# Slots for raw weight units opened at units 24, 27, 42 and 76

### What is the reference?

```python
h = rmsnorm(x, g_mix); z = h @ w_in                       # u, q, k, v, forget logits
o_fox  = fox_attention(q, k_all, v_all, c_q, c_all)       # forgetting attention, with cached keys for the sample
o_pool = pool_mixer(u, pool_hist, w_pool, pool_scale)     # trailing means minus the token
x = x + concat([o_pool, o_fox]) @ w_o
mk, mv = memory_kv(mem, g_mkv, w_mk, w_mv)
x = x + attention(rmsnorm(x, g_xq) @ w_mq, mk, mv) @ w_mo # memory cross-attention, 256 tokens
up = rmsnorm(x, g_ffn) @ w_up                             # a | b, 2816 columns each
x = x + (silu(causal_conv3(a)) * b) @ w_down
y = rmsnorm(x, g_final)
```

### What does the change do?

Raw slots open at four points instead of two: 11 from unit 24, 13 from unit 27, 17 from unit 42 (15 before) and 19 from unit 76 (as before). They lie over constants, the end of `x_lo`, `decay_s` and other data; units 24 and 27 get waits for the last readers of these.

```diff
-RAW_SLOTS = {0: 8, 42: 15, 76: 19}
+RAW_SLOTS = {0: 8, 24: 11, 27: 13, 42: 17, 76: 19}
 HI_SLOTS = {0: 7, 36: 9, 66: 11}
-RAW_FROM, RAW_MORE = list(RAW_SLOTS)[1:]
+RAW_CST, RAW_KEYS, RAW_FROM, RAW_MORE = list(RAW_SLOTS)[1:]
...
-        here[0] = room
-        more_raw(RAW_SLOTS[0], RAW_SLOTS[0] + 4)
-        w_hi += [place(f"w_hi{s}", [P, 1024], F32R) for s in range(HI_SLOTS[0], HI_SLOTS[HI_FROM])]
         here[0] = -(-(at["cst"] + 4 * CST["mean"].start) // 32) * 32
-        more_raw(RAW_SLOTS[0] + 4, RAW_SLOTS[0] + 6)
+        more_raw(RAW_SLOTS[0], RAW_SLOTS[0] + 2)
...
         here[0] = end_a - 4 * 1024
+        more_raw(RAW_SLOTS[0] + 2, RAW_SLOTS[RAW_CST])
+        here[0] = at["decay_s"]
+        more_raw(RAW_SLOTS[RAW_CST], RAW_SLOTS[RAW_KEYS])
+        w_hi += [place(f"w_hi{s}", [P, 1024], F32R) for s in range(HI_SLOTS[0], HI_SLOTS[HI_FROM])]
+        here[0] = room
+        more_raw(RAW_SLOTS[RAW_KEYS], RAW_SLOTS[RAW_KEYS] + 2)
+        here[0] = at["mk_own"] + 8 * 1024
+        more_raw(RAW_SLOTS[RAW_KEYS] + 2, RAW_SLOTS[RAW_FROM])
         here[0] = at["mk_own"]
         more_raw(RAW_SLOTS[RAW_FROM], RAW_SLOTS[RAW_MORE])
...
             for n in range(5, NU):
                 if raw_before(n) >= 0:
                     sp.wait_ge(weight_used, raw_before(n) + 1)
+                if n == RAW_CST:
+                    sp.wait_ge(diff_done, 1)
+                    sp.wait_ge(picks_ready, 1)
+                    sp.wait_ge(small_lo_ready, 2)
+                if n == RAW_KEYS:
+                    sp.wait_ge(weight_used, used("ck", 0))
+                    sp.wait_ge(k_own_ready, PAIRS)
                 if n == RAW_FROM:
                     sp.wait_ge(sc_exp, HEADS)
                     sp.wait_ge(early_stored, 16 * 4)
```

More of the change, by code:

```diff
@@ L394, in build @@
         assert here[0] <= end_v and at["mv_lo"] + 4 * MT * D <= at["w_raw%d" % (RAW_SLOTS[0] - 1)]
-        here[0] = room
-        more_raw(RAW_SLOTS[0], RAW_SLOTS[0] + 4)
-        w_hi += [place(f"w_hi{s}", [P, 1024], F32R) for s in range(HI_SLOTS[0], HI_SLOTS[HI_FROM])]
         here[0] = -(-(at["cst"] + 4 * CST["mean"].start) // 32) * 32
-        more_raw(RAW_SLOTS[0] + 4, RAW_SLOTS[0] + 6)
+        more_raw(RAW_SLOTS[0], RAW_SLOTS[0] + 2)
         assert here[0] <= at["cst"] + 4 * CST["conv_w"].start
         here[0] = end_a - 4 * 1024
+        assert here[0] >= at["pts_new"] + 4 * HEADS * MS_
+        more_raw(RAW_SLOTS[0] + 2, RAW_SLOTS[RAW_CST])
+        assert here[0] <= end_a, (here[0], end_a)
+        here[0] = at["decay_s"]
+        more_raw(RAW_SLOTS[RAW_CST], RAW_SLOTS[RAW_KEYS])
+        assert here[0] <= at["k_own"]
+        w_hi += [place(f"w_hi{s}", [P, 1024], F32R) for s in range(HI_SLOTS[0], HI_SLOTS[HI_FROM])]
+        here[0] = room
+        more_raw(RAW_SLOTS[RAW_KEYS], RAW_SLOTS[RAW_KEYS] + 2)
+        assert here[0] <= at["decay_s"]
+        here[0] = at["mk_own"] + 8 * 1024
         assert here[0] >= at["mos_tok"] + 4 * MEM
-        more_raw(RAW_SLOTS[0] + 6, RAW_SLOTS[RAW_FROM])
-        assert here[0] <= end_a, (here[0], end_a)
+        more_raw(RAW_SLOTS[RAW_KEYS] + 2, RAW_SLOTS[RAW_FROM])
+        assert here[0] <= end_a - 4 * 1024
         here[0] = at["mk_own"]
         more_raw(RAW_SLOTS[RAW_FROM], RAW_SLOTS[RAW_MORE])
-        assert here[0] <= end_a - 4 * 1024
         here[0] = at["mq_tok"]
```

### Where does the old version spend its time?

One profiled execution on the slowest core, in us unless ns is written; L12 is line 12 of the kernel. 1 busy time (PEld: TensorE's weight loads), 2 busy tenths in 40 slices (PEclk: granted clock), 3 DMA queues, 4 the chain that ended last, 5 costly groups with the idle time before them and its releaser, 6 DMA issues.

```text
span 317.3 us, 5526 instructions; the slowest of 8 cores (310.3 to 317.3 us)
## 1 busy us (share of the span) xinstructions
PE 295.4 (93%) x1708; PEld 209.2 (66%) x1708; DVE 217.4 (69%) x327; ACT 191.0 (60%) x300; POOL 38.1 (12%) x66
## 2 busy tenths in 40 slices
PE   5799999999999899999999989999999999988970
PEld 3577787998888688785656765655555555664530
DVE  0688197896845546409887359979978767677880
ACT  1787185645553556528785748698585547484342
POOL 3021000451581112100000000000000000000000
PEclk9599999999999799999999999999999999999997
DMA  6999812068579549349999997999999999999201
GB/s 125 315 328 300 276 68 66 21 183 246 171 235 302 180 177 285 121 168 313 308 343 338 343 279 288 301 307 329 341 330 332 309 306 311 333 337 348 103 0 39
DMA packets 22380, 77.78 MB, mean 245 GB/s; under 512 B 2861, under 2 KB 3005, under 8 KB 22224
## 3 DMA queue, kind: packets, MB, share of 16 engines
q1 hardware_dynamic: 21328, 75.07, 74.4%
q0 software_dynamic: 1024, 2.36, 2.2%
HBM read 75.46 MB, written 1.96 MB: 244 GB/s over the span
## 4 chain that ended last, share of the span: by engine, by line
PE 68%; DVE 9%; DMA 8%; ACT 5%; issue 5%; SPq 3%; DVEq 0%; ACTq 0%
PE ps L629 28%; PE ps L630 15%; DMA w_raw<-stream 8%; PE ps L623 5%; DVE w_lo L1468 4%; PE ps L683 4%; PE ps L686 3%; PE ps L700 3%; SPq L537 3%; ACT w_hi L1163 2%; PE ps L868 1%; DVE x_own_sb L1652 1%; PE ps L847 1%; PE ps L888 1%; PE ps L816 1%
## 5 line engine op out<-in xcount | busy, mean ns | idle before, releaser
L1468 DVE TENSOR_TENSOR w_lo<-w_raw,w_hi 128x1024 fp32r<-128x1024 f32 x106 | 128.0, 1240 | 39.2 <-ACT w_hi L1163 38.1
L1163 ACT ACTIVATE w_hi<-w_raw 128x1024 fp32r<-128x1024 f32 (+1 forms) x107 | 107.5, 1043 | 25.7 <-DMA w_raw<-stream 22.5
L629 PE MATMUL ps<-w_hi,xt_hi 128*76 128x512 f32 (+1 forms) x88 | 37.3, 428 | 0.0
L629 PE MATMUL ps<-w_hi,xt_lo 128*76 128x512 f32 (+1 forms) x88 | 32.8, 377 | 0.0
L629 PE MATMUL ps<-w_lo,xt_hi 128*76 128x512 f32 (+1 forms) x88 | 25.7, 378 | 0.4 <-DVE w_lo L1468 0.4
L623 PE MATMUL ps<-w_raw,xt 128*76 128x512 f32 (+1 forms) x48 | 20.7, 556 | 0.0
L629 PEld LDWEIGHTS ps<-w_hi,xt_hi 128*76 128x76 f32 x88 | 12.7, 145 | 8.0 <-issue 2.8
L629 PEld LDWEIGHTS ps<-w_hi,xt_lo 128*76 128x76 f32 x88 | 12.7, 145 | 8.0 <-issue 2.8
L630 PE MATMUL ps<-mem_hi,w_hi 128*128 128x256 f32 x64 | 17.6, 309 | 0.0
L629 PEld LDWEIGHTS ps<-w_lo,xt_hi 128*76 128x76 f32 x88 | 12.3, 144 | 7.4 <-issue 1.1
L630 PE MATMUL ps<-x_hi,w_hi 128*128 128x288 f32 x64 | 17.1, 296 | 0.0
(11 more groups left out here) (303 smaller groups left out, 588.6 us busy)
## 6 DMA issues: line engine op xcount, KB each, us to landing
w_raw<-stream SPq DMA_DIRECT2D x133, 512.0 KB, 13.7
x_raw<-x_by_feature SPq DMA_DIRECT2D x8, 288.0 KB, 9.6
mem_raw<-mem_by_feature SPq DMA_DIRECT2D x1, 1024.0 KB, 18.2
cst<-constants SPq DMA_DIRECT2D x1, 970.0 KB, 14.6
conv_a<-a_tok POOLq DMA_DIRECT2D x5, 152.0 KB, 7.1
w_raw<-stream SPq DMA_DIRECT2D x2, 256.0 KB, 5.4
x_own_sb<-x_own POOLq DMA_DIRECT2D x1, 304.0 KB, 9.9
g_fin<-g_final POOLq DMA_DIRECT2D x1, 304.0 KB, 9.4
```

The source lines that it names most:

```text
L629: return mm(out, x, w, start=start, stop=stop, skip_group_check=shared) if moves else (mm(out, w, x, start=start, stop=stop, skip_group_ch ...
L1163: return nc.scalar.activation(out, x, ACT.Copy, scale=scale)
L1468: return nc.vector.tensor_tensor(out, x, f32(hi), ALU.subtract)
```

### How long did it take before?

| what | before |
|---|---|
| median of 3 runs | 317.37 us (316.86 to 318.3) |
| the profiled execution's own time | 318.88 us |
| its span (slowest core, 6; the cores: 310.3 to 317.3) | 317.3 us |
| PE, DVE, ACT busy | 295.4, 217.4, 191.0 us |
| DMA moved | 77.78 MB, mean 245 GB/s |
| PE waits and work on the chain that ended last | PE 68%, DVE 9%, DMA 8%, ACT 5%, issue 5%, SPq 3% |

### Faster or slower?

New time over old: 0.9944, so faster.

| | before | changed |
|---|---|---|
| median, 8 runs each | 317.94 us | 315.59 us |
| ratio, 95% interval | | 0.9944 (0.9918 to 0.9970) |
| the profiled execution's own time | 318.88 us | 316.47 us |
| its span, slowest core | 317.3 us (core 6) | 314.9 us (core 7) |
| cores, from to | 310.3 to 317.3 us | 310.6 to 314.9 us |

The change is 0.56% faster, 1.8 us by the ratio. Now and then cores of one die are slower for a whole execution, by some per cent; the ratios leave such executions out, and a single one hardly moves a median of eight or more.

What follows compares the result with a forecast made beforehand. The prediction took the late weight stream, with DMA engines full from 140 us, as the bound: 3.3 us at unit 42 plus part of 1.8 us idle, less a part for engine order, gives 3.8 us, so 313.6 us (311.0 to 316.4).

Steps and rivals of the forecast that it cites:

- The stream set the end of the kernel before: From 140 us the DMA engines are full, 325 GB/s in 260 to 290 us; starting this earlier ends the kernel earlier.
- The new gates are cheap: Units 24 to 41 go sooner; unit 24's pooling products end at 89.05 us, about when its old slot came free.
- A stream 4 to 5 us ahead: Sum of 3.3 us at unit 42 and about half to all of 1.8 us idle between 180 and 200 us.
- unit 42 starting with the last exponential: Unit 42 starts at 134.6 us, no longer behind unit 33's matmuls ending at 136.35 us: 1.7 us won.
- unit 41 no longer waiting for unit 33: Unit 41 has long landed when unit 42 starts, which saves its 1.6 us in the stream.
- less idling between 180 and 200 us: DMA engines idle 1.8 us there with 15 slots full; 17 slots should win back about half to all.
- 3.8 us of this lead become time: Of the stream's 4 to 5 us lead, 3.8 us was to shorten the kernel, after a part is given back.
- ScalarE's and VectorE's order: Near the end, their fixed order gives back a part of the 4 to 5 us lead, leaving 3.8 us.

### Why was the prediction right in direction and wrong in size?

**The stream set the end of the kernel before: right, by a little over 1 us.** With half of the late stream's bytes left out the kernel before falls from 316.62 to 315.35 us, and with 36 matmuls (8.4 us of TensorE's work) left out it doesn't fall at all, 317.01 against 316.73 us.

**The new gates are cheap: right.** The forecast was that what units 24 and 27 now wait for is done early enough. The pooling products that unit 24 waits for end at 89.3 us in the changed kernel, 89.05 before. SP waits 3.6 us for them and 3.0 us at unit 27, but no wait of TensorE between 90 and 140 us is new.

**A stream 4 to 5 us ahead: right, if anything too small.** The forecast counted 3.3 us from unit 42 starting with the last exponential (1.7 us) and unit 41 no longer waiting for unit 33 (1.6 us), and 0.9 to 1.8 us from less idling between 180 and 200 us. The bytes moved show 4.1 us of lead at 180 us, 5.4 us at 196 us and 6.8 us at 280 us. Such a figure is good to 1 or 2 us: by 180 us the kernel before had moved 41.41 MB, and without the 36 late matmuls, which come only after that, 41.88 MB, 1.4 us more. Why the lead still grows behind 196 us was not tried. The early slots need the later ones: with the early slots but only 15 from unit 42, the DMA engines idled 26% of 180 to 200 us, the lead fell from 4.2 us at 180 us to 1.8 us at 196 us, and the kernel took 316.6 us, ratio 0.9989 (0.9956 to 1.0022). Whether the later ones need the early ones isn't shown: with 8 slots up to unit 41 and 17 from unit 42, two runs took 315.59 and 315.69 us, as little as the whole change, so what the early slots add to the time can't be seen above TensorE's floor. Nor could they run further ahead: SP waits 16.5 us, to 134 us, for the last exponential before it may issue unit 42.

**3.8 us of this lead become time: wrong, and this is the step that failed.** It became 1.8 us (ratio 0.9944, 0.9918 to 0.9970), and 1.0 us if 315.59 us is set against the 316.62 us that the kernel before took in 25 later runs. The forecast let the stream's lead pass to the end, less a small part for ScalarE's and VectorE's order, and never asked how far down TensorE's own work lies. TensorE's own back-to-back work, a floor little more than 1 us below the kernel before, is the main cause of the outcome. With half of the late bytes left out, so that the stream could no longer hold anything, the changed kernel took 315.68 us and the kernel before 315.35 us, where the change itself gives 315.59. And with 36 matmuls (8.4 us) left out, the changed kernel fell to 310.62 us (ratio 0.9841, 0.9791 to 0.9891) while before stayed at 317.01: the same lead is then worth 5.3 us by the ratios and 6.4 us by the medians. So the fixed order of ScalarE and VectorE, for which the forecast took a part of the lead off, gave back 1 us or so at most (a lead of 6.5 us there, 5.3 to 6.4 us of time).

**The sign was on the rows.** In the stretch from 260 to 290 us TensorE was busy 28.66 of 30 us in the kernel before, and without a break from 200 to 260 us. An earlier stream could save at most those 1.34 us and what idles after 290 us (0.74 and 0.88 us there), 2.96 us on the slowest core and 1.90 us in the mean of the eight, and in the changed kernel 0.65 us of it is left. The 22.5 us that ScalarE waited for landings weren't a measure of it: ScalarE runs ahead of TensorE, and TensorE waited for only a small part of them. 14 of those 22.5 us went, for 1.8 us of time.

The Trainium skill, Perfetto Trace Analysis, Identifying the Most-Contended Engine, says that matmul busy time is a poor measure of nearness to the roofline and has one use the share of peak arithmetic (MFU) and the busy share of weight loads instead. Weight loads were busy for 17.85 of those 30 us before and 19.00 after the change, a room of over a third that the halved stream didn't find; for the question asked here, how much an earlier landing can save, the gaps in TensorE's timeline gave the answer. The Trainium skill, Perfetto Trace Analysis, Optimization Strategy, advises to find the gaps on the engine that one optimizes for and what each of them waits for: that is the look that was left out.

### What carries over to other kernels?

Before crediting a faster producer with its whole lead, add up the gaps of the engine that consumes it, over the stretch in which the producer limits: as long as the consumer's own work stays the same, that sum, here 2.96 us on the slowest core and 1.90 us in the mean, caps the gain whatever the lead. A stream can stand on the chain that ended last and yet have the next limit just below it, here 1.3 us (316.62 us, and 315.35 us with half of its late bytes). Slots opened early only count if the slots opened later don't fill up again: follow the lead through every later stretch where the queue is full.

### What did the runs show of the hardware?

The stream of all eight cores ran at 321 to 334 GB/s per core between 240 and 280 us in both kernels, at a DMA share of 0.99 to 1.01. The Trainium skill, HBM Reference, Specifications (TRN2), gives about 358 GB/s as a core's effective share of its memory; no core here reached that over those 40 us, and only short stretches come to it: 357 GB/s at most in a slice of 7.9 us on the changed kernel's page, and 365 GB/s in 5 us of before (290 to 295 us, core 6).

The cores differ: the stream of before ended between 288.7 and 295.6 us on the eight cores, and their spans, 310.3 to 317.3 us, followed it at a distance of 20 to 23 us. In the changed kernel the distance is 25 to 27 us. The time is that of the slowest core, and it is the late cores that came closer: the longest span fell from 317.3 to 314.9 us, the shortest stayed, 310.3 and 310.6 us. The fastest core of before had only 0.64 us of waits of TensorE late in the kernel, so an earlier stream had nothing to give it.

TensorE's granted clock stayed at 1.00 from 200 us to the last matmul in before and in the changed kernel, whose late waits are 1.34 us or shorter. Without the 36 matmuls, before had a wait of 4.91 us on its slowest core, and behind it products of 256 columns came every 0.21 us instead of every 0.12 us until 283 us. The changed kernel without them had only waits of 0.75 and 0.87 us behind 279 us on its cores 1, 3 and 5, and their clock fell there too (0.50 from 282 to 284 us on core 1), while five cores with like waits kept theirs until their last matmul.
